# A ring of two for the early tiles, and the first loads, halves and gathers of the experts moved ahead

## The edit

The early tiles' ring of buffers goes from four to two (`EARLY_RING`), and tile b's successor in the same buffer is b + 2. The spread loads two further tiles of u (2 and 3 of the experts) after the two it has transposed, and fetches the first five gathered rows; the row buffers move to a place that lives across both stages. The experts' own first loads of u are left out, the halves of tiles 2 and 3 come first in ScalarE's and VectorE's order, and ScalarE's first tiles are reordered. In the spread, VectorE's loop is unrolled, and the first keys and the iota are read from f16 copies. `SPREAD_JOBS` is 0, so no row products run in the spread.

```diff
+EARLY_RING = 2
+ROWS = 5
+SPREAD_JOBS = 0
...
-        E = EarlyTiles(nc, io, T, S, EARLY_S, EARLY_R * PEER_H, EARLY_S * NBLOCK)
+        E = EarlyTiles(nc, io, T, S, EARLY_RING, EARLY_R * PEER_H, EARLY_S * NBLOCK)
+
+        def ring_at(blk, b):
+
+            return blk * (EARLY_S // EARLY_RING) + b // EARLY_RING, b % EARLY_RING
...
-                    nc.vector.tensor_tensor(right[r][:], lanes(T.iota[:], 1, P, BANK_T, P),
-                                            lanes(key1_t[:, toks], 2, P, BANK_T, P), ALU.is_equal)
...
+                nc.vector.tensor_tensor(right[r][:], lanes(iota1[:], 1, P, BANK_T, P),
+                                        lanes(key1[:, toks], 2, P, BANK_T, P), ALU.is_equal)
...
                         if half == 0 and b + 1 < EARLY_S:
-                            E.turn(pe, blk, b + 1)
+                            E.turn(pe, *ring_at(blk, b + 1))
...
-                        E.hidden(pe, blk, b, half)
+                        E.hidden(pe, *ring_at(blk, b), half)
...
+            def fetch(q):
+                if q >= ROWS:
+                    pool.wait_ge(row_used, q - ROWS + 1)
+                nc.gpsimd.indirect_dma_start(
+                    out=F.rows[q % ROWS][:], out_offset=None, in_=io.peer_u[0],
+                    in_offset=bass.IndirectOffsetOnAxis(ap=T.row_index[:, 0, q:q + 1], axis=0)).then_inc(
+                        row_loaded[q % ROWS], 16)
...
                 for b in range(EARLY_S):
-                    E.keep(sp, blk, b)
-                    if not last:
-                        E.load(sp, blk + 1, b)
+                    E.keep(sp, *ring_at(blk, b))
+                    if b + EARLY_RING < EARLY_S or not last:
+                        E.load(sp, *ring_at(blk, b + EARLY_RING))
...
+            for b in range(2):
+                rows = slice((N_EARLY + 2 + b) * P, (N_EARLY + 3 + b) * P)
+                sp.wait_ge(next_turned, b + 1)
+                sp.dma_start(F.u_in[b][:], io.peer_u[0, rows, :]).then_inc(next_loaded, 16)
...
-                    if m % GROUP == 0 and not (first and m == 0):
+                    if m % GROUP == 0:
                         load_g(m // GROUP, n)
...
-                    elif not (first and m < 2):
+                    elif not (first and m < 4):
...
-                    if first and m == 2:
-                        load_g(0, 0)
...
+            hi_u(2, 2)
+            hi_v(0)
+            gelu(1)
+            hi_u(3, 3)
+            hi_v(1)
+            hi_a(0)
+            hi_a(1)
+            for n in range(2, NE):
...
-                if 0 < n < EARLY_FROM - 1:
+                if 2 < n < EARLY_FROM - 1:
                     lo_u(n + 1, m + 1)
...
+            lo_u(2, 2)
+            lo_u(3, 3)
             for n in range(NE):
                 step(n)
```

More of the change, by code:

```diff
@@ L1890, in spread_weights @@
         right = [S.sb(f"right{r}", [P, BANK_T, P], F16) for r in range(RING)]
-        key2, w_hi, w_lo = (S.sb(n, [P, DSEQ], F16) for n in ("key2", "w_hi", "w_lo"))
+        iota1 = S.sb("iota1", [P, P], F16)
+        key1, key2, w_hi, w_lo = (S.sb(n, [P, DSEQ], F16) for n in ("key1", "key2", "w_hi", "w_lo"))
         stage = [S.sb(f"stage{b}", [P, NKEYS, TB]) for b in range(2)]
@@ L1900, in spread_weights @@
         F = T.first
+        row_loaded = [S.sem(f"row_loaded{b}") for b in range(ROWS)]
+        row_used = S.sem("row_used")
         next_loaded = S.sem("next_loaded")
@@ L1915, in _ @@
             c.step(nc.vector.tensor_copy(iota[:], lanes(T.iota[:], 2, P, P, BANK_T)))
+            c.step(nc.vector.tensor_copy(iota1[:], T.iota[:]))
+            c.step(nc.vector.tensor_copy(key1[:], key1_t))
             c.link(nc.vector.tensor_copy(key2[:], key2_t))
@@ L1918, in _, with row_job @@
             c.link(nc.vector.tensor_tensor(w_lo[:], w_t, w_hi[:], ALU.subtract))
[L1919 to L1928, removed]
-                    nc.vector.tensor_tensor(right[r][:], lanes(T.iota[:], 1, P, BANK_T, P),
-                                            lanes(key1_t[:, toks], 2, P, BANK_T, P), ALU.is_equal)
-                    dve.wait_ge(same_done, blk * STEPS + s + 1)
-                    nc.vector.tensor_tensor(left[r][:, 0], same[s % 2][:], each(w_hi), ALU.mult)
-                    nc.vector.tensor_tensor(left[r][:, 1], same[s % 2][:], each(w_lo), ALU.mult).then_inc(built, 1)
+            def row_job(q):
+                row = F.rows[q % ROWS][:]
+                dve.wait_ge(row_loaded[q % ROWS], 16 * (q // ROWS + 1))
+                nc.vector.scalar_tensor_tensor(row, row, 1.0, T.xs[:, 0, :], ALU.mult, ALU.mult,
+                                               accum_out=T.row_hid[:, 0, q:q + 1]).then_inc(row_used, 1)
@@ new lines, in _, with each @@
+            ALL = NBLOCK * STEPS
+            for n in range(ALL):
+                s, r = n % STEPS, n % RING
+                toks = slice(n * BANK_T, (n + 1) * BANK_T)
+                def each(x):
+                    return lanes(x[:, toks], 1, P, P, BANK_T)
+                nc.vector.tensor_tensor(same[s % 2][:], iota[:], each(key2), ALU.is_equal).then_inc(same_done, 1)
+                dve.wait_ge(spread, BASE - RING + 1 + n)
+                nc.vector.tensor_tensor(right[r][:], lanes(iota1[:], 1, P, BANK_T, P),
+                                        lanes(key1[:, toks], 2, P, BANK_T, P), ALU.is_equal)
+                dve.wait_ge(same_done, n + 1)
+                nc.vector.tensor_tensor(left[r][:, 0], same[s % 2][:], each(w_hi), ALU.mult)
+                nc.vector.tensor_tensor(left[r][:, 1], same[s % 2][:], each(w_lo), ALU.mult).then_inc(built, 1)
+                for q in range(SPREAD_JOBS * n // ALL, SPREAD_JOBS * (n + 1) // ALL):
+                    row_job(q)
@@ L1956, in step @@
                         if half == 0 and b + 1 < EARLY_S:
-                            E.turn(pe, blk, b + 1)
+                            E.turn(pe, *ring_at(blk, b + 1))
                         elif half == 0 and not last:
-                            E.turn(pe, blk + 1, 0)
-                        E.hidden(pe, blk, b, half)
+                            E.turn(pe, *ring_at(blk + 1, 0))
+                        E.hidden(pe, *ring_at(blk, b), half)
             E.turn(pe, 0, 0)
@@ L2002, in step @@
                         if half == 0 and b + 1 < EARLY_S:
-                            E.split(act, blk, b + 1)
+                            E.split(act, *ring_at(blk, b + 1))
                         elif half == 0 and not last:
-                            E.split(act, blk + 1, 0)
-                        E.gelu(act, blk, b, half)
+                            E.split(act, *ring_at(blk + 1, 0))
+                        E.gelu(act, *ring_at(blk, b), half)
             E.split(act, 0, 0)
@@ L2022, in _ @@
             E.prime_gpsimd(pool)
-            with pool.Fori(0, NBLOCK) as blk:
-                for b in range(EARLY_S):
-                    E.low(pool, blk, b)
+            def fetch(q):
[5 more added lines that the diff above has]
+                        row_loaded[q % ROWS], 16)
+            BLOCKS_TILES = EARLY_S * NBLOCK
+            fetched = 0
+            for n in range(BLOCKS_TILES):
+                E.low(pool, *ring_at(n // EARLY_S, n % EARLY_S))
+                upto = SPREAD_JOBS * (n + 1) // BLOCKS_TILES + ROWS if SPREAD_JOBS or n + 1 == BLOCKS_TILES else 0
+                for q in range(fetched, upto):
+                    fetch(q)
+                fetched = max(fetched, upto)
+            for b in range(ROWS):
+                pool.wait_ge(row_loaded[b], 16 * (SPREAD_JOBS // ROWS + 1))
         @block.sync
@@ L2038, in step @@
                                      stage[slot][:].rearrange("p i t -> p (i t)")).then_inc(stored[slot], 16)
-            for b in range(EARLY_S):
+            for b in range(EARLY_RING):
                 E.load(sp, 0, b, again=False)
@@ L2047, in _ @@
             step(NBLOCK - 1, True)
+            for b in range(2):
+                rows = slice((N_EARLY + 2 + b) * P, (N_EARLY + 3 + b) * P)
+                sp.wait_ge(next_turned, b + 1)
+                sp.dma_start(F.u_in[b][:], io.peer_u[0, rows, :]).then_inc(next_loaded, 16)
             for slot in range(2):
                 sp.wait_ge(stored[slot], BASE + 16 * NBLOCK)
+            sp.wait_ge(next_loaded, 64)
             E.all_kept(sp, EARLY_S * NBLOCK)
@@ L2058 @@
 NE = NKEYS
-ROWS = 5
 def experts(nc, io, T):
@@ L2077, in experts @@
         v_lo = [[S.sb(f"v_lo{g}{j}", [P, D], F16) for j in range(GROUP)] for g in range(2)]
-        rows = [S.sb(f"rows{b}", [P, D]) for b in range(ROWS)]
-        row_hid = S.sb("row_hid", [P, NS, PICKS])
+        rows, row_hid = T.first.rows, T.row_hid
         row_a = S.sb("row_a", [P, NS, PICKS])
@@ L2115, in experts @@
         EARLY_FROM = LATE * LOOP
+        LATE_JOBS = JOBS - SPREAD_JOBS - 2 * N_EARLY
         def jobs_before(n):
             late, early = min(n, EARLY_FROM), max(n - EARLY_FROM, 0)
-            return min(JOBS, 6 * late + 2 * early)
```

(39 more changed lines are left out.)

## What the kernel has to compute

```python
def peer_mixer(x2, w_q, sub_keys, u, v):
    ...
    cand_i = (i_top[:, :, 0, :, None] * PEER_NKEYS + i_top[:, :, 1, None, :]).reshape(...)
    best_s, best_pos = lax.top_k(cand_s, PEER_TOPK)
    idx = jnp.take_along_axis(cand_i, best_pos, axis=-1)
    g = jax.nn.softmax(best_s, axis=-1).astype(x2.dtype)
    ...
    def block(args):
        xc, ic, gc = args
        h = jnp.einsum('td,ted->te', xc, jnp.take(u, ic, axis=0))
        a = jax.nn.gelu(h, approximate=False) * gc
        return jnp.einsum('te,ted->td', a, jnp.take(v, ic, axis=0))
```

## Where the time went without the edit

| What | Measured |
|---|---|
| time, median of 3 runs | 3127.78 us (3124.86 to 3131.33) |
| the profiled execution's own time / its span | 3127.37 us / 3125.7 us |
| TensorE (PE) busy | 2975.7 us, 95% of the span |
| VectorE (DVE) busy | 2313.1 us, 74% |
| building of "right", VectorE, L1929 | x192, 722 ns each, 138.6 us |
| early-tile matmuls, each of L238, L239, L240 | x768, 327 ns each by their records |
| store of an early tile, 384 KB | 2.5 us from issue to landing |
| store of the dense table, 2048 KB | 8.6 us from issue to landing |

### One profiled run, no edit

One profiled execution on the slowest core, in us unless ns is written; L12 is line 12 of the kernel. 1 busy time (PEld: TensorE's weight loads), 2 busy tenths in 40 slices (PEclk: granted clock), 3 DMA queues, 4 the chain that ended last, 5 costly groups with the idle time before them and its releaser, 6 DMA issues.

```text
span 3125.7 us, 48327 instructions
## 1 busy us (share of the span) xinstructions
PE 2975.7 (95%) x17450; PEld 1671.2 (53%) x17450; DVE 2313.1 (74%) x4671; ACT 993.3 (32%) x1420; POOL 1271.3 (41%) x875
## 2 busy tenths in 40 slices
PE   7989998899995999999679999999999999999999
PEld 4445464455553777777445555555555554444444
DVE  3355475369997666666388888888888888999996
ACT  4322364234432555555222222222222222222221
POOL 1013011034333121222266666666655655555562
PEclk9999899999997999999889999999999999999999
DMA  3110101212211455555598888888888878888884
GB/s 99 55 54 14 55 1 34 68 60 75 75 36 68 163 201 190 178 186 195 202 319 275 282 272 273 291 285 274 274 273 284 292 258 285 299 305 297 307 290 170
DMA packets 256176, 594.95 MB, mean 190 GB/s; under 512 B 20768, under 2 KB 127408, under 8 KB 252976
## 3 DMA queue, kind: packets, MB, share of 16 engines
q1 hardware_dynamic: 180016, 318.63, 30.3%
q0 software_dynamic: 73728, 268.47, 24.3%
q10 hardware_dynamic: 2304, 6.29, 0.6%
HBM read 513.63 MB, written 79.69 MB: 190 GB/s over the span
## 4 chain that ended last, share of the span: by engine, by line
PE 43%; DMA 3%; DVE 2%; issue 1%; SPq 1%; ACT 0%; POOL 0%; DVEq 0%; ACTq 0%
PE f_y L238 9%; PE f_y L240 9%; PE f_y L239 9%; PE f_hid L238 5%; PE f_hid L239 5%; PE f_hid L240 5%; DMA f_v_in<-in_peer_v 2%; PE f_u_ps L2181 2%; SPq L2147 1%; DMA f_g_in<-dense_weights 1%; DMA f_rows<-in_peer_u,p_row_index 1%; DVE f_rows L2320 1%; DVE p_h L2330 1%; DVE p_h L2312 0%; DVE f_a_lo L2362 0%
## 5 line engine op out<-in xcount | busy, mean ns | idle before, releaser
L238 PE MATMUL f_y<-f_v_hi,f_a_hi 128*128 128x512 f16 x1536 | 583.1, 380 | 12.8 <-DVE p_h L2312 12.7
L239 PE MATMUL f_y<-f_v_lo,f_a_hi 128*128 128x512 f16 x1536 | 582.9, 379 | 0.0
L240 PE MATMUL f_y<-f_v_hi,f_a_lo 128*128 128x512 f16 x1536 | 582.7, 379 | 0.0
L2279 POOL DMA_INDIRECT f_rows<-in_peer_u,p_row_index x256 | 354.2, 1383 | 210.2 <-DVE f_rows L2320 128.5
L2279 POOL DMA_INDIRECT f_rows<-in_peer_v,p_row_index x256 | 310.6, 1213 | 286.0 <-DVE p_h L2330 256.8
L2320 DVE SCALAR_TENSOR_TENSOR f_rows<-f_rows,p_xs 128x1024 f32<-128x1024 f32 x256 | 380.2, 1519 | 50.2 <-DMA f_rows<-in_peer_u,p_row_index 50.2
L2330 DVE SCALAR_TENSOR_TENSOR p_h<-f_rows,f_row_a,p_h 128x1024 f32<-128x1024 f32 x256 | 397.9, 1554 | 20.8 <-DMA f_rows<-in_peer_v,p_row_index 13.9
L2312 DVE SCALAR_TENSOR_TENSOR p_h<-f_y,p_h 128x512 f32<-128x512 f32 x384 | 263.2, 685 | 105.6 <-PE f_y L240 103.3
L2290 POOL TENSOR_TENSOR f_v_lo<-f_v_in,f_v_hi 128x1024 f16<-128x1024 f32 x128 | 281.3, 2197 | 143.9 <-ACT f_v_hi L2254 142.6
L238 PE MATMUL f_hid<-p_act_hi,x_u_hi 128*128 128x384 f16 x1008 | 330.4, 328 | 2.0 <-DVEq L2297 2.0
L239 PE MATMUL f_hid<-p_act_lo,x_u_hi 128*128 128x384 f16 x1008 | 330.4, 328 | 0.0
(11 more groups left out here) (314 smaller groups left out, 5343.0 us busy)
## 6 DMA issues: line engine op xcount, KB each, us to landing
f_v_in<-in_peer_v SPq DMA_DIRECT2D x128, 512.0 KB
dense_weights<-e_stage SPq DMA_DIRECT2D x24, 2048.0 KB, 8.6
f_g_in<-dense_weights SPq DMA_DIRECT2D x32, 1536.0 KB
x_u_in<-in_peer_u SPq DMA_DIRECT2D x64, 512.0 KB
e_u_in<-in_peer_u SPq DMA_DIRECT2D x48, 512.0 KB
x_gel<-early_tiles SPq DMA_DIRECT2D x64, 384.0 KB
early_tiles<-e_gel SPq DMA_DIRECT2D x48, 384.0 KB, 2.5
a_w_in<-in_w_in SPq DMA_DIRECT2D x24, 512.0 KB, 3.7
```

The lines of the kernel that those rows point to most:

```text
L238: pe.matmul(out, a_hi, b_hi, start=first, stop=False)
L239: pe.matmul(out, a_hi, b_lo, start=False, stop=False)
L240: return pe.matmul(out, a_lo, b_hi, start=False, stop=last)
L2279: nc.gpsimd.indirect_dma_start(out=rows[q % ROWS][:], out_offset=None, in_=table, in_offset=bass.IndirectOffsetOnAxis(ap=T.row_index[:, ti ...
```

## Expected

The prediction took TensorE to set the spread's pace, stalling in order for loads in the ring of two: 3128 + 205 for the stalls - 20 for the passage = 3313 us, range 3250 to 3375.

## On the chip

Slower: a run takes 9.5% more time than it did.

The changed kernel took 3423.11 us (median of 4 runs, 3419.52 to 3428.56) against 3126.86 us for the kernel before: a ratio of 1.0947, 95% interval 1.0925 to 1.0968, or 296 us slower. Its profiled execution has a span of 3424.7 us and a mean granted clock of 0.947 (0.976 before).

The account below looks back on a forecast made before the run.

Parts of the forecast that it names:

- the direction: Whole kernel: slower by over 0.2%, given 0.93; within 0.2% 0.02; faster by over 0.2% 0.05.
- The wait: Spread, ring of two: TensorE stalls for the load before the transposes of tiles 2 to 47, 46 x 4.5 = about 205 us.
- The issue: Early tile's end in the old trace: GELU starts at 1302.20, the load is issued only at 1303.45, behind the tile's store.
- The load's landing: Spread: transposes start at best 3.4 us after the load's issue, as at the stage's first load.
- the added 0.5 us: Spread: an estimate for the store ahead of the load and, every second tile, the dense store right behind it.
- the sum: Whole kernel: 3128 us, plus 205 for the stalls, less 20 for the passage, gives 3313 us.
- the gain of 20 us: Passage from spread to experts: TensorE's waits of 15.5 and 14.0 us, 29.5 together, are aimed at; 20 us counted.
- The f16 copies: Spread, VectorE: should make building "right" cheaper but buy nothing on the path, as VectorE waits 181.4 us for TensorE's matmuls.

## Looking back

### Why the direction was right and the size too small

**The main cause of the measured outcome** is the place of one load in the spread, the stage that builds the dense table of weights and computes the early tiles in between. With two buffers, SyncE issues the load of tile n+2 only after tile n's GELU, and TensorE's next work but two short spread steps is to transpose that tile. It waits 47 times, 215.5 us in the trace, and the clock, lower after the waits, adds 90.8 us of busy time to the spread (488.3 to 579.1 us). Less the 4.8 us of such waits that were there before, 215.5 - 4.8 + 90.8 = 301.5 us, which is the spread's growth from 494 to 796 us. Shown by runs: with the load issued ahead of the store, and so a tile earlier, the changed kernel took 3121.1 us, as fast as the kernel before; with nothing changed but the ring, the kernel before took 3425.4 us instead of 3124.9.

**The wait was forecast rightly.** The reading that TensorE, in order, must stall about 4.45 us for each of tiles 2 to 47, 205 us in all, met 215.5 us, 4.6 us each. It came from the old trace: the start of the transposes, the issue of the load 1.25 us after the GELU's start, and 3.4 us from the issue of the stage's first load to its transposes. The issue met its mark, 1.25 us again. The load's landing was sized a little short: 3.4 us and 0.5 us added for the stores, against a median of 4.2 us. With the load issued ahead of the store, but still after the GELU, the wait fell by 0.57 us a tile, from 215.5 to 188.5 us. That is the store's turn in SyncE's order (0.58 us from its issue to the load's), which the forecast had in its issue time already; it is no proof of the added 0.5 us.

**The step that failed is the sum, which ended with the wait.** It priced the idle time and took TensorE's work after it at the old pace, without saying why. In the two tiles followed in the trace the clock stood at 0.50 (1.2 GHz) for 3 to 4 us of work after the wait, and the matmuls started 0.32 instead of 0.16 us apart. Over the spread this is 90.8 / 47 = 1.9 us a tile that the forecast of 3313 us did not have, and it is 91 of the 110 us by which that fell short; most of the rest is the gain of 20 us below. Filling the wait with matmuls that are thrown away, the load coming no earlier, took 91.2 us off (3331.9 us) and held the clock at 1.00. The Trainium skill, "TensorE: Matmul & The Clock Gate", section "HAM oscillation — how this bites in real kernels", describes a kernel whose waits for transfers re-throttle TensorE at every tile. The trace agrees: at one wait of 4.86 us the clock had a mean of 0.72 within it and stood at 0.50 behind it, and it was at 1.00 before the next.

**The gain of 20 us in the passage from the spread to the experts did not come.** The forecast took two waits of TensorE's transposes, 15.5 us for a low half of u and 14.0 us for loads, and counted two thirds as won. After the change both are gone, and one wait of 31.4 us for the load of the fifth tile stands in their place. The trace points to SyncE's order as its source; its queue in the kernel after:

```profile
1831.81 28.80 SPq L2195 DMA_DIRECT2D f_v_in<-in_peer_v  x4
1860.65 0.43 SPq L2182 DMA_DIRECT2D f_g_in<-dense_weights  x1
1861.13 11.77 SPq L2193 DMA_DIRECT2D x_u_in<-in_peer_u  x1
```

The loads of u that would stand between these four loads of v were dropped, since the spread now makes them; so the next load of u comes behind all four, which took from 1831.81 to 1860.6 to go out. In the kernel before, a load of u went out between loads of v:

```profile
1526.37 0.82 SPq L2154 DMA_DIRECT2D f_v_in<-in_peer_v  x2
1527.25 0.42 SPq L2150 DMA_DIRECT2D x_u_in<-in_peer_u  x1
```

The changed kernel with the spread's load issued ahead of the store, which keeps all of the passage's changes, has the same wait (31.2 us) and is within 0.2% of the kernel before (ratio 0.9992, interval 0.9982 to 1.0002). That the order of v and u in SyncE's queue is what keeps the gain away is read from the trace and was not tried.

**The f16 copies were rightly given no worth, but not for the reason given alone.** VectorE did wait for TensorE, even longer than before (491.2 us against 181.4). Yet the copies did not make the building of "right" cheaper at all, which the forecast took for granted. The mean fell from 722 to 688 ns, but with the ring alone changed, and f32 still read, it was 688 ns too, and with f16 and the load ahead of the store it was 730 ns. The medians hardly differ (min/median/max ns; the kernel before and the ring alone, which read f32, then the changed kernel and the one with the load ahead of the store, which read f16):

```profile
L1929 DVE TENSOR_TENSOR e_right<-p_iota,p_picked_all x192: 677/686/1331, 998.2 to 1501.6; 128x512 f16<-128x512 f32 x192
L1933 DVE TENSOR_TENSOR e_right<-p_iota,p_picked_all x192: 681/686/694, 996.0 to 1798.1; 128x512 f16<-128x512 f32 x192
L1949 DVE TENSOR_TENSOR e_right<-e_iota,e_key x192: 680/687/696, 999.7 to 1806.5; 128x512 f16<-128x512 f16 x192
L1949 DVE TENSOR_TENSOR e_right<-e_iota,e_key x192: 677/690/1499, 998.4 to 1502.1; 128x512 f16<-128x512 f16 x192
```

### What to carry to other kernels

With fewer buffers, look at where the load stands in its queue: a buffer is free when its last reader is done, and a load queued behind a later event (a GELU, a store) gives that slack away; exchanging the load and the store was worth 302 us here. The Trainium skill, "DMA: Bandwidth & Descriptors", section "Rules for kernel authors", says to issue a transfer early and to wait on it late; the run with the load moved ahead agrees, 3121.1 against 3423.1 us. And when a change makes TensorE wait some us at every tile, price the work behind the wait at the lower clock: here that was another 1.9 us on a wait of 4.6 us.

### What the runs showed of the hardware

- Work that is thrown away can pay: 1222 extra matmuls in the waits took 91.2 us off. The clock stayed at 1.00 in 500 us of the spread, where its mean had been 0.86.
- Wait and clock do not add up simply. Cutting the wait by 27.0 us in all, by issuing the load ahead of the store but still after the GELU, lowered the spread's clock from 0.86 to 0.80 and added 28.3 us of busy time; a tile took 17.2 us either way.
- Reading f16 instead of f32 did not speed up VectorE's comparison for "right" on 128x512 elements: medians of 686 ns (f32) and 687 ns (f16) in the two kernels with a ring of two and the load behind the store. The comparison for "same", from f16 to f16 and of the same size, took 418 ns on the mean in the changed kernel. Their operands are broadcast along different axes; whether that is the reason was not tried.
